# Who empties PSUM in the mixer, and when the first operands are split

**Trace summary.** How to read it: one execution, slowest core, us unless ns; L and a number is a source line. 1 busy time by engine, 2 the same in 40 slices (tenths; PEclk the granted TensorE clock), 3 DMA queues, 4 the chain that set the end, 5 groups by cost and what they waited for, 6 DMA issues and landing times.

```text
span 2387.2 us, 29580 instructions
## 1 busy us (share of the span) xinstructions
PE 2009.8 (84%) x12486; PEld 1360.6 (57%) x12486; DVE 978.4 (41%) x1667; ACT 728.4 (31%) x1168; POOL 48.5 (2%) x51
## 2 busy tenths in 40 slices
PE   6999767877777887777779699979989899989987
PEld 3556313333432433332335399758879799785686
DVE  3534322112221222123434344567754645554476
ACT  4323121101110111113111243444444544543365
POOL 0000000000000000000000000000000000000011
PEclk8989899899989999888889999989989899999999
DMA  9967899999999999999999955416235455350430
GB/s 372 418 230 292 331 411 417 413 413 414 414 414 411 414 415 414 409 404 414 399 408 413 346 190 177 166 44 195 96 124 169 135 182 179 119 188 18 141 126 25
DMA packets 210435, 672.09 MB, mean 282 GB/s; under 512 B 11504, under 2 KB 134512, under 8 KB 152192
## 3 DMA queue, kind: packets, MB, share of 16 engines
q1 hardware_dynamic: 210304, 670.21, 72.9%
HBM read 669.12 MB, written 1.05 MB: 281 GB/s over the span
## 4 chain that ended last, share of the span: by engine, by line
PE 53%; DMA 30%; DVE 11%; ACT 3%; issue 1%; POOL 0%; SPq 0%; DVEq 0%; ACTq 0%; POOLq 0%
DMA ring<-in_w 21%; PE pb L231 12%; PE pb L233 12%; PE pb L232 12%; DMA ring<-in_w_a 6%; PE pb L1775 3%; DVE WB L329 3%; DMA ring<-in_w_in 2%; PE pb L1799 2%; PE pb L770 2%; ACT WB L323 1%; DMA ring<-in_w_mod 1%; PE pb L994 1%; PE pb L964 1%; PE pb L3031 1%
## 5 line engine op out<-in xcount | busy, mean ns | idle before, releaser
L329 DVE TENSOR_TENSOR WB<-ring,WB 128x1024 fp32r<-128x1024 f32 (+3 forms) x370 | 426.5, 1194 | 465.0 <-ACT WB L323 464.4
L323 ACT ACTIVATE WB<-ring 128x1024 fp32r<-128x1024 f32 (+3 forms) x370 | 361.1, 1025 | 726.4 <-DMA ring<-in_w_a 455.1
L231 PE MATMUL pb<-HH,WB 128*128 128x256 f32 (+1 forms) x1680 | 496.4, 295 | 16.9 <-DVE WB L329 5.4
L232 PE MATMUL pb<-HL,WB 128*128 128x256 f32 (+1 forms) x1680 | 485.3, 289 | 0.0
L233 PE MATMUL pb<-HH,WB 128*128 128x256 f32 (+1 forms) x1680 | 484.8, 289 | 0.0
L1775 PE MATMUL pb<-ring,big 128*32 128x512 f32 x2048 | 296.7, 672 | 149.4 <-DMA ring<-in_w 132.7
L231 PEld LDWEIGHTS pb<-HH,WB 128*128 128x128 f32 x1680 | 332.5, 198 | 46.2 <-issue 22.7
L232 PEld LDWEIGHTS pb<-HL,WB 128*128 128x128 f32 x1680 | 332.1, 198 | 2.2 <-issue 2.1
L233 PEld LDWEIGHTS pb<-HH,WB 128*128 128x128 f32 x1680 | 331.6, 197 | 0.0
L1775 PEld LDWEIGHTS pb<-ring,big 128*32 128x32 f32 x2048 | 47.1, 113 | 362.9 <-DMA ring<-in_w 275.8
L1799 PE MATMUL pb<-ring,big 128*32 128x512 f32 x1024 | 165.3, 637 | 56.6 <-DMA ring<-in_w 47.9
(11 more groups left out here) (449 smaller groups left out, 1975.4 us busy)
## 6 DMA issues: line engine op xcount, KB each, us to landing
ring<-in_w SPq DMA_DIRECT2D x384, 1024.0 KB, 14.3
ring<-in_w_a SPq DMA_DIRECT2D x66, 1024.0 KB, 12.0
ring<-in_w_in SPq DMA_DIRECT2D x38, 1024.0 KB, 6.7
ring<-in_w_ada SPq DMA_DIRECT2D x36, 1024.0 KB, 6.5
ring<-in_w_b SPq DMA_DIRECT2D x33, 1024.0 KB, 5.1
ring<-in_w_mod SPq DMA_DIRECT2D x24, 1024.0 KB, 10.6
ring<-in_w_out SPq DMA_DIRECT2D x8, 1024.0 KB, 6.2
ring<-in_b_w_in SPq DMA_DIRECT2D x8, 1024.0 KB, 6.5
```

Source lines behind the costliest of these rows:

```text
L231: pe.matmul(o, l[0], r[0], start=start, stop=False)
L232: pe.matmul(o, l[0], r[1], start=False, stop=False)
L323: act.activation(WB[:, c % 2, 0, x:y], flat[:, x:y], ACT.Copy).then_inc(*A(("high", c, z)))
L329: dve.tensor_tensor(WB[:, c % 2, 1, x:y], flat[:, x:y], WB[:, c % 2, 0, x:y].bitcast(F32), ALU.subtract).then_inc(*V(("low", c, z), *([("f ...
```

**Old kernel.**

| what | before |
|---|---|
| time, median of 3 (lowest to highest) | 2390.23 us (2387.52 to 2397.26) |
| the profiled execution: its time, its span | 2388.61 us, 2387.2 us |
| busy over the span: TensorE, VectorE, ScalarE | 84%, 41%, 31% |
| a matmul of the products by rows, L231, weights into operands, 128x512: median, longest | 0.389 us, 0.763 us |
| 1564 to 1610 us (gates, Fourier): TensorE busy, granted clock | 36.82 of 46.00 us, 0.89 |
| 1610 to 1650 us (first head): TensorE busy, granted clock | 37.11 of 40.00 us, 0.91 |
| 1650 to 1685 us (second head) | 34.13 of 35.00 us, 1.00 |
| 1685 to 1725 us (third head) | 36.66 of 40.00 us, 0.96 |
| 1725 to 1755 us (projections for the fourth) | 23.00 of 30.00 us, 0.99 |

**Task.**

```python
def swiglu(u, w13, w2):
    a, b = jnp.split(u @ w13, 2, axis=-1)
    return (jax.nn.silu(a) * b) @ w2

def half_ffn(h, shift, scale, gate, g_pre, g_post, w13, w2):
    u = modulate_2(rmsnorm_2(h, g_pre), shift, scale)
    return h + 0.5 * gate * rmsnorm_2(swiglu(u, w13, w2), g_post)
...
def project(u, w_in, b_in, conv_w, conv_b):
    p = u @ w_in + b_in
    xf = p[..., COL_F:COL_Q]
    qk = jax.nn.silu(dwconv(p[..., COL_Q:COL_V], conv_w, conv_b))
    q = to_heads(qk[..., :M_WIDTH])
    k = to_heads(qk[..., M_WIDTH:])
    v = to_heads(p[..., COL_V:COL_O])
    o = p[..., COL_O:COL_GATES]
...
        num = a[..., None] * jnp.einsum("bhtd,bhde->bhte", qx, C) + jnp.einsum("bhts,bhse->bhte", s, vx)
        den = a * jnp.einsum("bhtd,bhd->bht", qx, n) + jnp.sum(s, axis=-1)
        h = num / jnp.maximum(jnp.abs(den), jnp.exp(-m_t))[..., None]
...
def bidir_mlstm(q, k, v, gate_pre, state_f, state_b):
...
    return h_f + flip(h_b), s_f, s_b

def merge(y_fourier, h, o, g_f, g_m, head_g, w_four, w_mproj, w_out):
    B, H, T, dh = h.shape
    hn = rmsnorm_2(h.transpose(0, 2, 1, 3), head_g.reshape(M_HEADS, M_HEAD_DIM)).reshape(B, T, M_WIDTH)
    hm = jax.nn.sigmoid(o) * hn
    y = jax.nn.sigmoid(g_f) * (y_fourier @ w_four) + jax.nn.sigmoid(g_m) * (hm @ w_mproj)
    return y @ w_out
```

**Modification.**

- In the mixer, the columns of q and k, with their bias, are copied from PSUM into the padded rows of the convolution by ScalarE (`padded`), no longer by VectorE.
- The forward values are scaled by their inverse denominators on ScalarE while they leave PSUM; VectorE computes the denominators of both token tiles of a direction together and adds the backward values.
- For the last head, VectorE's work takes one step of the projections, not four, between its own steps; its sigmoid on ScalarE comes before its norm; its turn on TensorE comes after seven steps of the branches, not three.
- On VectorE, the Fourier input is taken from PSUM ahead of the split of the chunk after it.
- In four of the five products by rows (`fa`, `wo2`, `fb`, `wo3`) the first two operands are split before the last gating, merging or attention step, and the PSUM banks are waited for one by one.

```diff
 pe_half:
         pe_rows(pe, name, F.nt, 22, F.s0 + 22, [2 * i for i in range(F.nt)], lambda n: rb(n, T_), lambda i: 128 * i,
-                lambda n: [("lowR", name, n)])
+                lambda n: [("lowR", name, n)], waits=lambda i, j: [("glu" if i else "silu", name, 10, j)])
 act_half (dve_half in the same way):
         for p in range(11):
+            if p == 10:
+                for n in range(2):
+                    act_operand(act, name, n, F.hid[:, n, :], T_, [("glu", name, 0, n)])
...
-        act_operand(act, name, 0, F.hid[:, 0, :], T_, [("glu", name, 10, 1)])
         for n in range(22):
-            if n < 21:
-                act_operand(act, name, n + 1, F.hid[:, n + 1, :], T_, [])
+            if 1 <= n < 21:
+                act_operand(act, name, n + 1, F.hid[:, n + 1, :], T_, [("glu", name, (n + 1) // 2, (n + 1) % 2)])
 pe_mixer, finish:
-            yield
-            yield
-            yield
+            for _ in range(3 if h < 3 else 7):
+                yield
 pe_mixer, wo2:
+                waits=lambda i, j: [("merge" if i else "sigmoid", 3, j, 1)])
 act_mixer, proj:
+            def padded(u, b, bi):
+                act.wait_ge(*at("proj", h, u))
+                act.wait_ge(*(at("conv", h, u - 2) if u >= 2 else at("conv", h - 1, u + 2) if h else at("pads_m")))
+                act.activation(pads[u % 2][:, 1:257], PB[u % 2][:, 0:256], ACT.Identity, bias=col(b, bi)).then_inc(*A(("pj", h, u)))
+
             if h < 4:
...
+                for c0, b, u0 in ((CQ, "b_q", 0), (CK, "b_k", 2)):
+                    sp_.upto(chunk_at[(c0, h)] + 1)
+                    for f in range(2):
+                        yield
+                        yield
+                        yield
+                        padded(u0 + f, b, 2 * h + f)
+                        if u0 + f == 2:
+                            act.wait_ge(*at("conv", h, 1))
+                            silu(qTm[z], [])
+                        yield
 act_mixer, finish:
+            def sigmoid():
+                act.wait_ge(*at("pj", h + 1, 7))
+                for i in range(2):
+                    act.activation(so[:, i, :], so[:, i, :], ACT.Sigmoid).then_inc(*A(*([("so", h)] if i else [])))
+
+            if h == 3:
+                sigmoid()
             act.wait_ge(*at("hs", h))
...
+            if h < 3:
+                sigmoid()
+                yield
+            else:
+                for _ in range(6):
+                    yield
             act.wait_ge(*at("hs_turned", h))
 act_mixer, mlstm:
+            act.wait_ge(*at("inverse", h, 0))
+            for t in range(2):
+                act.activation(hs[h % 2][:, t, :], PB[OB[t]][:, 0:256], ACT.Copy, scale=st[:, 48 + t:49 + t]).then_inc(*A(("den", h, 0, t)))
 act_mixer, end (dve_mixer in the same way):
+                if p == 3 and q == 2:
+                    for n in range(2):
+                        act_operand(act, "wo2", n, yTm[:, n, :], 256, [("yT", 0, n), ("merged", 3, 2, 1)])
 dve_mixer, fourier:
-            for q in range(2):
-                sp_.upto(s_mix + 2 + q)
-                yield
+            sp_.upto(s_mix + 2)
+            yield
             dve.wait_ge(*free_before("sc3"))
             dve.wait_ge(*landed("hg"))
             dve.wait_ge(*at("zf"))
             for i in range(2):
                 dve.tensor_tensor(zf[:, i, :], PB[6 + i][:, :], hg[:, 1024:1536], ALU.add).then_inc(*V(*([("zf_out",)] if i else [])))
+            sp_.upto(s_mix + 3)
+            yield
 dve_mixer, conv:
-            bname, bi = ("b_q", ci) if ci < 8 else ("b_k", ci - 8)
-            pad = pads[1 - npad[0] % 2]
-            npad[0] += 1
-            dve.wait_ge(*last("v"))
-            dve.wait_ge(*at("proj", h, u))
-            dve.tensor_scalar(pad[:, 1:257], PB[u % 2][:, 0:256], col(bname, bi), None, ALU.add).then_inc(*V(("pj", h, u)))
+            pad = pads[u % 2]
+            dve.wait_ge(*at("pj", h, u))
 dve_mixer, finish:
-            yield
+            for _ in range(1 if h < 3 else 6):
+                yield
 dve_mixer, mlstm:
             for d in range(2):
+                dn = st[:, 48 + 2 * d:50 + 2 * d]
                 for t in range(2):
...
+                    dve.tensor_copy(dn[:, t:t + 1], PB[OB[2 * d + t]][:, 256:257]).then_inc(*V())
+                dve.wait_ge(*last("v"))
+                dve.scalar_tensor_tensor(dn, dn, -1.0, dn, ALU.mult, ALU.max).then_inc(*V())
+                dve.wait_ge(*last("v"))
+                dve.tensor_tensor(dn, dn, gc[:, 1, :, 4 * d + h], ALU.max).then_inc(*V())
+                dve.wait_ge(*last("v"))
+                dve.reciprocal(dn, dn).then_inc(*V(("inverse", h, d)))
                 if d == 0:
                     yield
+                    continue
+                dve.wait_ge(*last("v"))
+                for t in range(2):
+                    dve.wait_ge(*at("den", h, 0, t))
+                    dve.scalar_tensor_tensor(hs_[:, t, :], PB[OB[2 + t]][:, 0:256], dn[:, t:t + 1], hs_[:, t, :], ALU.mult, ALU.add).then_inc(
+                        *V(("den", h, 1, t), *([("hs", h)] if t else [])))
 dve_mixer, heads:
         for h in range(4):
-            both(mlstm(h), proj(h + 1), 4)
+            both(mlstm(h), proj(h + 1), 4 if h < 3 else 1)
 third block, pe_rows of wo3:
-                order=(2, 0, 1))
+                waits=lambda i, j: [("key", 7, j)] if i == 0 else [("masked", 7, i), ("masked", 7, 0), ("pT3", 7)], order=(2, 0, 1))
 third block, act (dve in the same way):
+            if h == 6:
+                for n in range(2):
+                    act_operand(act, "wo3", n, yT3[:, n, :], T3, [("y3", n)])
```

More of the change, by code:

```diff
@@ L2162, in dve_half @@
         for p in range(11):
+            if p == 10:
+                for n in range(2):
+                    dve_operand(dve, name, n, F.hid[:, n, :], T_)
             for q in range(2):
@@ L2175, in dve_half @@
                 dve_decay_input(dve) if F is fa else dve_decay(dve)
-        dve_operand(dve, name, 0, F.hid[:, 0, :], T_)
         for n in range(22):
-            if n < 21:
+            if 1 <= n < 21:
                 dve_operand(dve, name, n + 1, F.hid[:, n + 1, :], T_)
@@ L2462, in pe_mixer @@
                             e.then_inc(*P(("merged", p, q, f), *([("used", c)] if f else [])))
-        pe_rows(pe, "wo2", 2, 8, o0, [4, 6], lambda n: rb(n, 256), lambda i: 128 * i, lambda n: [("lowR", "wo2", n)])
+        pe_rows(pe, "wo2", 2, 8, o0, [4, 6], lambda n: rb(n, 256), lambda i: 128 * i, lambda n: [("lowR", "wo2", n)],
+                waits=lambda i, j: [("merge" if i else "sigmoid", 3, j, 1)])
     def act_mixer(act, sp_):
@@ L2501, in silu @@
                 act.activation(x, x, ACT.Silu).then_inc(*A(*names))
+            def padded(u, b, bi):
+                act.wait_ge(*at("proj", h, u))
+                act.wait_ge(*(at("conv", h, u - 2) if u >= 2 else at("conv", h - 1, u + 2) if h else at("pads_m")))
+                act.activation(pads[u % 2][:, 1:257], PB[u % 2][:, 0:256], ACT.Identity, bias=col(b, bi)).then_inc(*A(("pj", h, u)))
             if h < 4:
-                sp_.upto(chunk_at[(CQ, h)] + 1)
-                for _ in range(8):
-                    yield
-                sp_.upto(chunk_at[(CK, h)] + 1)
-                for _ in range(6):
-                    yield
[L2510 to L2513, removed]
+                for c0, b, u0 in ((CQ, "b_q", 0), (CK, "b_k", 2)):
[9 more added lines that the diff above has]
+                        yield
             for c0, hh in ((CV, h), (CO_, h - 1)):
@@ L2587, in act_mixer @@
                 sp_.upto(m0 + 4 * p + q + 1)
-        act_operand(act, "wo2", 0, yTm[:, 0, :], 256, [("yT", 3, 1), ("merged", 3, 2, 1)])
+                if p == 3 and q == 2:
+                    for n in range(2):
+                        act_operand(act, "wo2", n, yTm[:, n, :], 256, [("yT", 0, n), ("merged", 3, 2, 1)])
         for n in range(8):
-            if n < 7:
-                act_operand(act, "wo2", n + 1, yTm[:, n + 1, :], 256, [])
+            if 1 <= n < 7:
+                act_operand(act, "wo2", n + 1, yTm[:, n + 1, :], 256, [("yT", (n + 1) // 2, (n + 1) % 2)])
             if n % 2 == 0:
@@ L2639, in gates @@
             for x in pads:
-                dve.memset(x, 0.0).then_inc(*V())
+                dve.memset(x, 0.0).then_inc(*V(*([("pads_m",)] if x is pads[1] else [])))
             dve.memset(va[0][:, :, 256:257], 1.0).then_inc(*V())
@@ L2691, in fourier @@
                 yield
-        npad = [0]
         def conv(h, u, dst, ci):
@@ L2782, in mlstm @@
             for d in range(2):
+                dn = st[:, 48 + 2 * d:50 + 2 * d]
                 for t in range(2):
-                    o = PB[OB[2 * d + t]]
-                    dn = st[:, 48 + 2 * d + t:49 + 2 * d + t]
                     dve.wait_ge(*at("num", h, d, t))
[L2787 to L2799, removed]
+                    dve.tensor_copy(dn[:, t:t + 1], PB[OB[2 * d + t]][:, 256:257]).then_inc(*V())
```

(23 more changed lines are left out.)

**Outcome.** Change in run time: -1.6%.

| what | after |
|---|---|
| time, median (lowest to highest) | 2350.99 us (2345.96 to 2358.6) |
| the kernel before, beside it | 2393.74 us (2387.52 to 2398.9) |
| ratio, 95% interval | 0.9838 (0.9818 to 0.9858), that is 38.8 us (34.0 to 43.6) of 2393.7 |
| the profiled execution: its time, its span | 2345.96 us, 2344.2 us |
| busy over the span: TensorE, VectorE, ScalarE | 85%, 41%, 31% |

The time lies in the forecast range, but the gain of 38.8 us is a quarter larger than the 31 us that were added up for it.

What follows compares the result with a forecast made beforehand. TensorE was taken to set the pace in the touched half, losing time to short waits and slow matmuls after them. Four terms summed to 31 us of 2390, giving 2359 us, range 2345 to 2375 us.

Steps and rivals of the forecast that it cites:

- The Fourier input: Third term: the Fourier input waits 4.1 us behind a weight split; 2.5 us come back.
- The operands: First term: early splitting of row products' first two operands saves about 9 us of waits and some 6 us of slow matmuls.
- The last head: Second term: reordered work ends waits of 4.1 and 3.8 us, together 8 us, and takes back 3 us of clock loss.
- The value tiles: Fourth term: the projections' waits for value tiles, 7.5 us, shrink by about 3 us as VectorE loses work.
- the clock's term: Slow matmuls behind waits: some 6 us saved at the row products' operands, 3 of 4.8 us at the last head.
- ScalarE's evictions: Fourth term's cause: VectorE loses sixteen evictions and half the scaling, so projections' waits shrink by about 3 us.
- The new order: Second and third terms: last head's 8 us of waits and 3 us of clock, plus 2.5 us at the Fourier input.
- the slower end: ScalarE, waiting in program order, starves TensorE in each of four heads: 44 us lost, about 2404 us; chance of slower 0.04.

**Why the prediction held in its range and fell short in the clock.**

The main cause of the gain: TensorE waits 22.0 us less (86.7 to 64.7 us idle from the first touched stage on), and the same 6024 matmuls are busy for 18.9 us less (941.7 to 922.9), because fewer of them run at the lower of the clock's two levels. In the stretches with a granted clock of 0.50 TensorE was busy for 70.4 us before and 33.2 us after; half of the difference, 18.6 us, is the estimate of what that saves. Of it, 15.9 us stood behind waits that the change ended or shortened, 2.7 us elsewhere. That the clock has a price of its own is shown by filling eight of the old waits with useless matmuls: the other engines kept their pace, and the kernel took 12.4 us less (ratio 0.9948, 0.9936 to 0.9961), two thirds of the 18.9 us.

- That TensorE sets the pace and that short waits carry part of the cost was right. The prediction counted on 9 + 8 + 2.5 + 3 = 22.5 us of waits to be ended; 22.0 us ended. That the two sums agree so closely is luck. The Fourier input brought 2.6 us for 2.5. The operands brought 6.6 us for 9: the four first waits that went were only 6.9 us (1.9, 2.4, 1.0 and 1.6). The last head brought 6.4 us for 8: its waits of 4.1 us at each of two places went, and one of 1.8 us for a weight split came. The value tiles brought 4.7 us for 3, and a padded column that ScalarE now copies out 1.5 us (2.4 to 0.9), which no term had.
- The step that failed is the clock's term, the slow matmuls behind the waits. It had 6 us at the operands and 3 us at the last head, 9 us in all, and none behind the Fourier input or in the projections. The profiled executions have 18.9 us, and the timing leaves 38.8 - 22.0 = 16.8 us for it (12.0 to 21.6). By half of the busy time at clock 0.50, the operands had 4.3 us, the last head 5.5, the Fourier input about 3 and the projections about 3. For the last head the prediction read 20 us that end at 1775 us, inside a slow stretch behind the second wait that runs on to 1778.6. The Fourier part is the plainest place: put at 2.5 us, it gained 5.6 us, 26.89 to 21.28, as its granted clock rose from 0.87 to 1.00; with its wait merely filled it took 23.92 us, so that 3.0 us were clock and 2.6 us wait.
- Two of the parts were sized wrongly, in opposite directions. The operands were put at 9 + 6 = 15 us, and with that edit alone the kernel took 6.9 us less (4.3 to 9.8). ScalarE's evictions were put at 3 us, and brought 9.1 us alone (5.5 to 12.7). The new order was put at 11 + 2.5 = 13.5 us, and brought 16.7 us alone (10.3 to 23.2), which agrees within its interval. The four terms add up to 31.5 us, written as 31, and the slower end of 44 us more comes to 2403 us, written as 2404; neither matters here.
- The way to a slower end, ScalarE starved by waits in its own list, did not come about. Its padded column takes 0.46 us in the median where VectorE's took 0.48, and with the copies and scalings moved to ScalarE alone the kernel was faster by 9.1 us. But these moves are not the main cause either: VectorE's 17.6 us of saved work shortened TensorE's idle time by only 6.5 us.

The loss had been in sight in the trace of before: behind a wait of 1.94 us for a first operand stood matmuls of 0.63 us that take 0.39 in the median. The Trainium skill (TensorE: Matmul & The Clock Gate, section "HAM oscillation — how this bites in real kernels") tells of a kernel whose repeated waits each send TensorE back to the lower of its two rates, so that the slow matmuls are lost on top of the wait. The trace agrees: the granted clock was 0.87 around the Fourier wait and 0.82 around those of the last head, and 1.00 in both once the engine had work.

What stays open is how the clock's share adds up over the three parts of the change: the early operands, the new order, the copies on ScalarE. Idle time is additive (6.2, 8.7 and 6.5 us, beside 22.0). The busy time of the profiled executions is not (0.9, 8.4 and -1.9 us, beside 18.9), but these are single executions, that of the third part the longest of six and that of the whole the shortest of four, and by the timings 32.7 us beside 38.8 is not clear of noise. Filling only three waits with useless matmuls gained 3.0 us in place at the Fourier products, but 1.4 us (-1.7 to 4.5) in the time. That waits left empty give the loss back was seen at one place of one execution of that kernel: behind an unfilled wait of 3.3 us the same projections took 18.16 us at clock 0.84, where they had taken 15.66 us at 1.00. That this explains the whole time is argued, not shown.

**What to carry to other kernels.**

A wait of TensorE, where TensorE sets the pace, is to be priced with what runs slowly behind it: here 22 us of ended waits brought 39 us. To learn the clock's price before mending the waits, put matmuls that nobody reads into them; if the kernel gets faster, that much is there to be had. But fill all the waits of a region: eight filled brought 12.4 us, three of these eight showed nothing clear of noise in the time. And order comes before relief: letting VectorE do the awaited piece first brought 16.7 us with no work moved, moving 17.6 us of work away from it brought 9.1. The intervals, 10.3 to 23.2 and 5.5 to 12.7 us, overlap a little.

**What the hardware showed beyond that.**

A kernel became faster by more work: with 183 extra matmuls, which kept TensorE busy for 23.2 us, the time fell by 12.4 us, since they stood in waits and the granted clock of the last thousand microseconds rose from 0.96 to 0.97. The other 6024 matmuls of that stretch took 15.3 us less.

The granted clock also varies where nothing differs. In 19 executions of the kernel before its mean lay between 0.922 and 0.936, and the time between 2387.03 and 2395.95 us. And with only the first two operands split early, the third block up to its last product took 142.49 us at a granted clock of 0.94, beside 138.05 us at 0.98 in the kernel with the whole change, whose instructions there are the same. A difference of some four microseconds between two profiles is thus no sign of the code until its clock has been looked at.
